# One ring of eight weight slots in order of use, weight stores spread over four tiles, the last transposes released earlier

## What was changed

The two rings become one ring of eight slots, filled in the order of use of all pieces. The `w_in` pieces are stored in tile 0 and loaded plainly from tile 1 on (before: stored in tile 1, plain from tile 2). Of the 16 `w_up` pieces ten are stored in tile 0 and six in tile 1 (before: eight in tile 1, eight in tile 2); the `w_down` pieces are stored in tiles 1, 2 and 3 (4, 8 and 4 of them; before: eight each in tiles 1 and 2). SyncE's queue stores a piece up to three places ahead in the order of use. The `w_out` pieces come after four instead of six `w_down` pieces. The DMA transposes of the last tile's second norm no longer wait for the down products of the tile before; their place and that of `u2_mod` in their queues stay. The parts of TensorE's program are not touched.

```diff
-    def __init__(self, ring, n, tile, kind, pc, slot):
-        self.ring, self.n, self.tile, self.kind, self.pc, self.slot = ring, n, tile, kind, pc, slot
-        first_plain = {"win": 1, "wout": 0, "wup": 1 + pc % 2, "wdn": 1 + pc % 2, "gate": 0}[kind]
+    def __init__(self, ring, n, tile, kind, pc):
+        self.ring, self.n, self.tile, self.kind, self.pc = ring, n, tile, kind, pc
+        first_plain = {"win": 0, "wout": 0, "wup": 0 if 2 <= pc < 12 else 1, "wdn": (1, 2, 3, 2)[pc % 4], "gate": 0}[kind]
         self.cast = tile <= first_plain
-        self.store = tile == min(first_plain, NT - 1) and kind != "gate"
+        self.store = tile == first_plain and kind != "gate"
+        self.slot = 0
...
 def piece_tables():
-    mix = []
+    mix = [Piece("mix", NMP * t + i, t, kind, pc) for t in range(NT) for i, (kind, pc) in enumerate(MIX)]
+    mlp, use = [], []
     for t in range(NT):
-        for i, (kind, pc) in enumerate(MIX):
-            n = NMP * t + i
-            mix.append(Piece("mix", n, t, kind, pc, n if n < 10 else (n + 2) % 4))
-    mlp = []
-    for t in range(NT):
-        names = [("wup", i) for i in range(16)]
-        if t == 0:
-            names += [("gate", i) for i in range(4)]
-        names += [("wdn", i) for i in range(16)]
-        for kind, pc in names:
-            n = len(mlp)
-            mlp.append(Piece("mlp", n, t, kind, pc, 8 + n if n < 2 else 4 + (n + 2) % 4))
+        u = [Piece("mlp", i, t, "wup", i) for i in range(16)]
+        g = [Piece("mlp", i, t, "gate", i) for i in range(4)] if t == 0 else []
+        d = [Piece("mlp", i, t, "wdn", i) for i in range(16)]
+        mlp += u + g + d
+        m = mix[NMP * (t + 1):NMP * (t + 2)]
+        if m:
+            first = u[:2] + m[:6] if t == 0 else m[:4] + u[:2] + m[4:6]
+            use.append(first + u[2:4] + m[6:9] + u[4:5] + m[9:10] + u[5:] + g + d[:4] + m[10:] + d[4:])
+        else:
+            use.append(u + d)
+    ring = sum(use, [])
+    for i, p in enumerate(mix[:NMP]):
+        p.slot = i if i < 10 else i - 10
+    for i, p in enumerate(ring):
+        p.slot = 8 + i if i < 2 else (i + 2) % 8
     last, landed = {}, {}
-    for p in mix[:10] + mlp + mix[10:]:
+    for p in mix[:NMP] + ring:
         q = last.get(p.slot)
         p.before = q
         if q:
@@ -111,7 +119,7 @@
         p.stored = (16 if p.store else 0) + (q.stored if q else 0)
         last[p.slot] = p
     home = {(p.kind, p.pc): p for p in mix + mlp if p.store}
-    return mix, mlp, home
+    return mix, mlp, home, use
...
-    MIXP, MLPP, HOME = piece_tables()
+    MIXP, MLPP, HOME, USE = piece_tables()
+    RING = sum(USE, [])
...
-        def mix_use(t):
-            m = [mix_piece(t + 1, i) for i in range(NMP)] if t + 1 < NT else []
-            u = [up_piece(t, i) for i in range(16)]
-            d = [dn_piece(t, i) for i in range(16)]
-            if not m:
-                return u + d
-            rest = u[2:4] + m[6:9] + u[4:5] + m[9:10] + u[5:]
-            tail = d[:6] + m[10:] + d[6:]
-            if t == 0:
-                return u[:2] + m[:6] + rest + [gate_piece(i) for i in range(4)] + tail
-            return m[:4] + u[:2] + m[4:6] + rest + tail
 
...
             def tp2(t, j):
                 q.wait_ge("xn2", 4 * t + j + 1)
                 q.wait_ge("up", 32 * t)
-                q.wait_ge("dk", 14 * t - 3)
-                if t == NT - 1:
+                if t < NT - 1:
+                    q.wait_ge("dk", 14 * t - 3)
+                else:
                     for i in range(4):
                         q.wait_ge("tk%d" % i, 16 * (t + 1 - KT_PE))
                 e.dma_start_transpose(out=V(u2T, j * 128, [[TT, 8], [1, 128]]), in_=n2_row(j)).then_inc(S["tp2_%d" % j], 16)
...
                     if n < N2_PE:
                         evac2(n, i)
+                    elif n == NT - 1:
+                        tp2(n, i)
             t = NT - 1
-            for j in range(4):
-                tp2(t, j)
...
+                if n == NT - 1:
+                    for k in range(8):
+                        u2_mod(n, k)
                 if n < N2_PE:
                     for kp in range(4):
                         evac2(n, kp)
             t = NT - 1
-            for k in range(8):
-                u2_mod(t, k)
...
-            for i in range(4):
-                load(q, up_piece(0, i))
-            load(q, up_piece(0, 4))
-            load(q, up_piece(0, 5))
-            cast_loads([mix_piece(0, i) for i in range(10, 14)])
-
-            for t in range(3):
-                cast_loads(mix_use(t))
+            for p in RING:
+                if p.cast:
+                    load(q, p)
...
-            def turn(pieces):
-                for p in pieces:
-                    if p.store and p.kind != "wout":
-                        store(q, p)
-                    if p.after and not p.after.cast:
-                        load(q, p.after)
+            def turn(i0, i1):
+                for i in range(i0, i1):
+                    if i + 3 < len(RING) and RING[i + 3].store:
+                        store(q, RING[i + 3])
+                    if RING[i].after and not RING[i].after.cast:
+                        load(q, RING[i].after)
             e.dma_start(out=small[:], in_=small_d.ap()).then_inc(S["small"], 16)
             e.dma_start(out=rsb[:], in_=wpool_d.ap()).then_inc(S["wpool"], 16)
             for g in range(2):
                 e.dma_start(out=V(gbc[g], 0, [[1, D]], n=4), in_=bgate_d.ap()[g]).then_inc(S["bg"], 16)
+            q.wait_ge(arrival(mix_piece(0, 7)), mix_piece(0, 7).landed)
+            for i in (0, 1, 2, 3, 8, 9, 4, 5, 6, 7):
+                store(q, mix_piece(0, i))
             gate_store(0)
             gate_load(0, 0)
             for j in range(4):
                 x_load(1, j)
+            for i in range(4):
+                load(q, mix_piece(1, i))
             for i in range(10, 14):
                 store(q, mix_piece(0, i))
+            for i in range(4, 6):
+                load(q, mix_piece(1, i))
+            end = 0
             for t in range(NT - 1):
                 n = t + 1
-                use = mix_use(t)
-                cuts = sorted(use.index(p) + 1 for p in (mix_piece(n, 3), up_piece(t, 0), up_piece(t, 3), mix_piece(n, 7)))
-                turn(use[:cuts[0]])
+                cuts = [RING.index(p) + 1 for p in (mix_piece(n, 3), up_piece(t, 0), up_piece(t, 3), mix_piece(n, 7), dn_piece(t, 0))]
+                cuts[:4] = sorted(cuts[:4])
+                turn(end, cuts[0])
                 tk(n, 0)
-                turn(use[cuts[0]:cuts[1]])
+                turn(cuts[0], cuts[1])
                 tk(n, 1)
                 if t and t % 4 == 0:
                     gate_load(1, t // 4)
-                turn(use[cuts[1]:cuts[2]])
+                turn(cuts[1], cuts[2])
                 tk(n, 2)
-                turn(use[cuts[2]:cuts[3]])
+                turn(cuts[2], cuts[3])
                 tk(n, 3)
                 if t == 0:
                     e.dma_start(out=wfb[:], in_=wf_d.ap()).then_inc(S["wfb"], 16)
                 if n % 4 == 0:
                     gate_load(0, n // 4)
-                at = use.index(dn_piece(t, 0))
-                turn(use[cuts[3]:at])
+                turn(cuts[3], cuts[4] - 1)
                 if t == 0:
                     gate_store(1)
                     gate_load(1, 0)
-                turn(use[at:])
+                end += len(USE[t])
+                turn(cuts[4] - 1, end)
             t = NT - 1
-            turn(mix_use(t))
+            turn(end, len(RING))
```

More of the change, by code:

```diff
@@ L243, in build_nc @@
         sems(*["tp1_%d" % i for i in range(4)], *["tp2_%d" % i for i in range(4)], *["tk%d" % i for i in range(4)])
-        sems(*["wc%d" % i for i in range(10)], *["wl%d" % i for i in range(8)], *["ws%d" % i for i in range(8)], *["da%d" % i for i in range(4)])
+        sems(*["wc%d" % i for i in range(10)], *["wl%d" % i for i in range(8)], *["ws%d" % i for i in range(10)], *["da%d" % i for i in range(4)])
         def cast(t, dt, off, dims):
@@ L1628, in ada_load @@
                 e.dma_start(out=V(*ada_home(hb), [[1, 4096]]), in_=wada_d.ap()[hb]).then_inc(S["da%d" % (hb % 4)], 16)
-            def cast_loads(pieces):
-                for p in pieces:
-                    if p.after and p.after.cast:
-                        load(q, p.after)
             e.memset(epsc[:], EPS).then_inc(S["eps"], 1)
```

## The program it belongs to

```python
mod = silu(c) @ w_ada + b_ada                     # (B, 6D), D = 1024
sh_a, sc_a, gt_a, sh_m, sc_m, gt_m = split(mod, 6)
u = rmsnorm(h, norm_mix_w) * (1 + sc_a) + sh_a
q, f_logit, v, g, p = split(u @ w_in)             # 4 x 512 | 512
o_rec  = hgrn2(q, f_logit, v, g)                  # chunks of 32, state 128 x 128 per head
o_pool = pool_mixer(p, w_pool, pool_scale)        # windows 2, 4, 8, 16
h = h + gt_a * (concat(o_rec, o_pool) @ w_out)
u = rmsnorm(h, norm_mlp_w) * (1 + sc_m) + sh_m
h = h + gt_m * (square(relu(u @ w_up)) @ w_down)  # 1024 -> 4096 -> 1024
out = rmsnorm(h, norm_final_w)
```

## Baseline

| what | us |
|---|---|
| time, median of 3 runs (lowest to highest) | 2953.07 (2945.03 to 2953.07) |
| the profiled execution: its own time, and the span of its slowest core | 2946.95, 2945.4 |
| spans of the 8 cores | 2899.8 to 2945.4 |
| TensorE matmuls busy | 2734.6 (93%) |
| VectorE, ScalarE busy | 1762.0 (60%), 1295.4 (44%) |
| chain that ended last | PE 82%, DMA 13%, issue 2%, ACT 1%, DVE 1% |

### Profiler output for the unedited kernel

How to read it: one execution, slowest core, us unless ns; L and a number is a source line. 1 busy time by engine, 2 the same in 40 slices (tenths; PEclk the granted TensorE clock), 3 DMA queues, 4 the chain that set the end, 5 groups by cost and what they waited for, 6 DMA issues and landing times.

```text
span 2945.4 us, 48349 instructions; the slowest of 8 cores (2899.8 to 2945.4 us)
## 1 busy us (share of the span) xinstructions
PE 2734.6 (93%) x16259; PEld 1382.7 (47%) x16568; DVE 1762.0 (60%) x3390; ACT 1295.4 (44%) x2303; POOL 66.8 (2%) x126
## 2 busy tenths in 40 slices
PE   4688998989999999999999999999999999999987
PEld 3353453444545545454454545445454544545433
DVE  3665475465575738567483856757385674748542
ACT  4464264353453616355361635536163553616231
POOL 1001101000000000000000000000000000000000
PEclk9789999999999999999999999999999999999999
DMA  9989788886667767565676756577675656766363
GB/s 174 189 179 186 142 198 199 185 242 175 170 208 217 233 164 222 165 174 194 188 250 161 234 168 183 192 190 235 165 227 167 187 190 187 240 170 193 131 177 129
DMA packets 266672, 558.36 MB, mean 190 GB/s; under 512 B 139440, under 2 KB 139568, under 8 KB 265152
## 3 DMA queue, kind: packets, MB, share of 16 engines
q1 hardware_dynamic: 126512, 371.11, 40.8%
q0 software_dynamic: 17424, 67.74, 14.5%
q10 hardware_dynamic: 122496, 116.41, 13.9%
HBM read 534.80 MB, written 57.70 MB: 201 GB/s over the span
## 4 chain that ended last, share of the span: by engine, by line
PE 82%; DMA 13%; issue 2%; ACT 1%; DVE 1%; SPq 0%; ACTq 0%; another core or an unknown queue 0%; POOL 0%; DVEq 0%; POOLq 0%
PE pb L675 27%; PE pb L689 24%; PE pb L488 8%; PE pb L655 8%; PE pb L516 7%; DMA wsl<-wdn_s 5%; PE pb L508 4%; DMA wsl<-w_down 2%; DMA wsl<-w_up 2%; DMA wup_s<-wsl 2%; DMA u2T<-w_ada 1%; PE pb L622 1%; PE pb L601 1%; PE pb L576 1%; PE pb L618 1%
## 5 line engine op out<-in xcount | busy, mean ns | idle before, releaser
L689 PE MATMUL pb<-wsl,hidT 128*128 128x512 bf16 x3998 | 914.2, 384 | 68.5 <-DMA wsl<-wdn_s 37.0
L675 PE MATMUL pb<-u2T,wsl 128*128 128x512 bf16 x3907 | 910.5, 381 | 45.1 <-DMA wsl<-w_up 24.3
L689 PEld LDWEIGHTS pb<-wsl,hidT 128*128 128x128 bf16 x4096 | 399.2, 99 | 561.0 <-issue 108.1
L675 PEld LDWEIGHTS pb<-u2T,wsl 128*128 128x128 bf16 x4064 | 387.5, 98 | 477.6 <-issue 51.2
L1218 DVE TENSOR_SCALAR pb<-pb 128x512 f32<-128x512 f32 x512 | 346.3, 694 | 228.1 <-PE pb L675 205.1
L1212 DVE TENSOR_TENSOR pb<-pb,gbc 128x512 f32<-128x512 f32 x256 | 178.4, 697 | 451.8 <-PE pb L689 422.6
L841 ACT ACTIVATE hidT<-pb 128x512 bf16<-128x512 f32 x512 | 298.6, 594 | 296.2 <-DVE pb L1218 295.7
L841 ACT ACT_TABLE_LOAD x98 | 125.7, 1283 | 638.6 <-PE pb L488 595.5
L1225 DVE SCALAR_TENSOR_TENSOR S<-S,decs,pb 128x128 f32<-128x128 f32 x1024 | 286.5, 342 | 66.0 <-ACT Sbf L841 29.2
L516 PE MATMUL pb<-wsl,ucT 128*128 128x256 bf16 x2048 | 245.0, 273 | 2.1 <-ACT vtok L841 1.3
L488 PE MATMUL pb<-ucT,wsl 128*128 128x512 bf16 x1004 | 227.7, 385 | 8.4 <-ACT ucT L841 7.4
(11 more groups left out here) (127 smaller groups left out, 1996.7 us busy)
## 6 DMA issues: line engine op xcount, KB each, us to landing
wsl<-wup_s SPq DMA_DIRECT2D x216, 512.0 KB, 5.0
wsl<-wdn_s SPq DMA_DIRECT2D x216, 512.0 KB, 4.1
wsl<-win_s SPq DMA_DIRECT2D x140, 512.0 KB, 5.3
xh<-x ACTq DMA_DIRECT2D x60, 512.0 KB, 6.6
wsl<-wout_s SPq DMA_DIRECT2D x60, 512.0 KB, 5.5
out<-xh ACTq DMA_DIRECT2D x60, 512.0 KB, 6.3
wsl<-w_down POOLq DMA_DIRECT2D x40, 512.0 KB, 9.1
wsl<-w_up POOLq DMA_DIRECT2D x38, 512.0 KB, 11.1
```

The source lines that it names most:

```text
L675: ins = e.matmul(pb[m % 4][:], lhsT=W8(p.slot, k, (m % 2) * 128, 128), rhs=row(u2T, k), start=k == 0, stop=k == 7)
L689: ins = e.matmul(pb[j][:], lhsT=V(hidT, k * TT + j * 128, [[1, 128]]), rhs=W4(p.slot, k % 4), start=k == 0, stop=k == 31)
```

## Measured

New time over old: 1.0335, so slower.

The changed kernel is slower: 3047.97 and 3049.44 us, against 2945.03 to 2953.07 us for the kernel before in the same comparison, a ratio of 1.0335 with a 95% interval of 1.0306 to 1.0364.

A forecast was written before the change was run, and what follows sets the result against it. With TensorE busy in 93% of the span, only its idle time ending on weight transfers could be won: 35 + 27 + 7 - 8 = 61 off 2953, or 2892, and 2888 us with some clock regained; range 2855 to 2928.

The forecast's parts named there:

- the one on the steady tiles: Down products in steady tiles: 27 of 37.0 us of waits for plain loads go, as five slots come free at once.
- The diagnosis of those waits: Steady tiles' down products: 37.0 us of waits laid to plain loads asked for only three pieces ahead.
- Early waits for cast loads: Up and down products in tiles 0 to 3: 35 of 45.5 us of waits go.
- The last tile's second norm, released earlier: Up product at the end: without its 8.6 us wait for a norm held back by down products, about 7 go.
- Ten more stores at the start: Start, DMA engines already 0.97 busy, TensorE waiting 30.4 us for adaLN weights: ten added stores charged 8 us.
- The way to a slower kernel that was named: DMA throughput sets early waits, SyncE's queue blocks loads behind stores, start loses 25 us: about 2965 us; slower given 0.07.

## Review

### Why the prediction was wrong

The prediction forecast 2888 us, faster; the changed kernel took 3047.97 and 3049.44 us, 3.4% slower. The main cause, shown by experiment: in the eleven turns whose norms are transposed by DMA, the plain weight loads that the ring of eight slots releases together behind the output product run beside these transposes, which then land after 15 to 24 us (medians) instead of 5 to 7 us, and the turns take 120.9 us longer in all on the slowest core. With the load queue held until the transposes had landed, and nothing else changed, the kernel took 2886.67 to 2906.07 us.

- **The step that failed** is the one on the steady tiles: five slots come free at once behind the output projection, so loads are asked for well ahead, worth 27 us. The waits for plain loads did go, 37.0 us to none. But the five loads were counted as a gain alone, without asking what else uses the DMA engines at that moment. There the kernel transposes two norms by DMA, issued from ScalarE's queue. Eight transposes held that queue for 51.9 us of a turn instead of 15.4 (medians), and TensorE's idle time in the eleven turns grew from 38.1 to 136.3 us, nearly all of it for the transposed norms and for ScalarE. With the load queue held during the transposes the slowest core's eleven turns took 1850.7 us against 1886.1 before, 35.4 less. That is near the 27 expected, but it is not shown that the ring gave it: the old rings were not run with such holds, and with all these transposes on TensorE the old rings and the new one took the same 170.1 us a turn.
- **The diagnosis of those waits was wrong as well.** The prediction laid the steady tiles' 37.0 us to too few slots. With the kernel before, its two rings of four kept and the norms transposed on TensorE, the waits were gone: the DMA transposes had a hand in them too, since the load that TensorE waited for landed after 14.2 us beside them and after 7.1 us without them (medians). The kernel before had the same collision in small, and its table of waits named only the victim, the load.
- **Early waits for cast loads, 35 us expected:** right. From the output product of tile 1 to that of tile 4, where TensorE does the transposes, the changed kernel took 35.3 us less on the slowest core.
- **The last tile's second norm, released earlier, 7 us expected:** the last stretch changed by +0.7 us, and TensorE's wait there only from 8.6 to 6.6 us. The transposes were issued 17.9 us after the start of the stretch instead of 43.8, but the last of them landed after 25.73 us instead of 11.87, so that they were done only 2 us earlier (59.6 instead of 61.6 us). The ring's loads took the gain back: with two rings of four and the rest of the change kept, they were done 28 to 31 us after the start of the stretch on every core, TensorE did not wait, and the stretch took 183.0 to 184.8 us, where the cores had taken 184.9 to 196.1 before the change.
- **Ten more stores at the start, 8 us charged:** the stretch to tile 1's output product grew by 16.2 us on the slowest core and by 11 us in the median of the cores. The store of the gate took 39.93 us to land behind them. With that store put first, the same time was lost at the adaLN and output weights, so the term was too small rather than misplaced.
- **The way to a slower kernel that was named,** throughput that keeps the early waits alive, did not happen: those waits fell from 45.5 to 1.4 us.

How the two transfers hurt each other shows in the packets. ScalarE's queue moved the same 122496 packets in 20.8% of the engines' time instead of 13.9%. In the trace's packet records of the slowest core (850 to 2740 us) a 256-byte transpose packet took 18 ns in the median in both kernels, but those over 100 ns went from 2.5% to 16.8%; with the load queue held for both norms they were 0.5%. A 4096-byte packet of SyncE's queue took 159 ns in the median. The Trainium skill, "DMA: Bandwidth & Descriptors", section "Queues, rings and completion order", says that each DMA engine goes round the queues that have work, one packet at a time, where a packet holds several descriptors, typically 9 to 17. The trace fits that, with small packets that wait for a neighbour's large one; it does not show the order of the packets within one engine, nor whether its records are the packets of that rule, so this last step is argued.

What stays open: what the two old rings would take with the load queue held during the transposes, and so what the eight slots are worth in the steady tiles; and whether the loss at the start could be avoided by storing these pieces later. With two rings of four and the rest as changed, the kernel was as fast as before (a ratio of 0.999), and the second norm's transposes recovered although the first norm's did not (17.0 us). The traces fit a backlog of loads that had cleared by then, but no run tests that alone.

### What to carry to other kernels

Before prefetching deeper, list what else runs on the DMA engines when the new slots come free, transfers that an engine soon waits for, such as these DMA transposes, above all, and see which engine's queue they hold while they are issued. If a burst of loads meets them, hold the burst for the few microseconds that they need: here two waits a tile in the load queue turned +3.4% into -1.7%. And a wait for a load in the profile names the late transfer, not what made it late: compare its landing at that place with the median of its kind (14.15 us against 4.1 in the kernel before) and look at what ran beside it and ahead of it in its queue.

### What the runs showed of the hardware

- A DMA transpose is dear to the engine that issues it when the DMA engines are busy: one issue held ScalarE's queue for 5.5 to 8.0 us in the median (by source) and up to 17.6 us in the changed kernel, against 1.3 us in the median with the loads held off.
- The mixture is inefficient for both sides: over whole turns of the changed kernel the DMA engines moved 177 to 183 GB/s at a busy share of 0.76 to 0.77, where with the loads held during the transposes they moved 198 to 199 GB/s at a share of 0.63 to 0.64. In two windows of 8 us around a stop of TensorE it was 130 and 109 GB/s, at shares of 1.32 and 1.25. Loads of the stored `w_in` pieces (`win_s`) landed after 8.7 us in the median, and after 4.3 us with the holds.
- TensorE's granted clock fell to 0.50 (its lower level, 1.2 GHz) in the 8 us in which it stood still, and was 0.72 in the next 8 us.
